# A hybrid state-space, attention and mixture-of-experts block on one core: the state-space part in chunks of 8 tokens with lag matrices

## The chip, the core and the metric

The kernel runs on one core of a Trainium2 chip. The core has five engines that issue their own instruction streams and meet at semaphores: TensorE (PE; its weight loads are listed apart as PEld), VectorE (DVE), ScalarE (ACT), GpSimd (POOL) and SyncE (SP, here only a queue of transfers). Time is device microseconds (us) of one execution, from the program's start to its end on the chip. A traced execution gives, besides its own time, a span from the first to the last instruction and every instruction with start, duration and what it waited for. All data are float32.

## What is computed

One layer on 512 tokens of width 1024. This is the reference without the expert part and its helpers:

```python
h = rms_norm(x, g_mix[layer])
proj = h @ w_in[layer]          # 1024 -> 512 (S5) + 512 (q) + 128 (k) + 128 (v) + 2048 (gates)
u_ssm, q, k, v, gate_logits = jnp.split(proj, splits, axis=-1)
q = partial_rope(rms_norm(q, q_norm[layer]), pos)
k = partial_rope(rms_norm(k, k_norm[layer]), pos)
ssm_y = s5_branch(u_ssm, ...)
attn_y = sliding_window_sink_attention(q, k, v, attn_sinks[layer])
ssm_out = ssm_y @ w_ssm_proj[layer]
attn_out = attn_y @ w_attn_proj[layer]
gates = jax.nn.sigmoid(gate_logits).reshape(bsz, s, N_BRANCHES, D_MODEL)
merged = gates[:, :, 0, :] * ssm_out + gates[:, :, 1, :] * attn_out
x = x + merged @ w_out[layer]
x = x + hierarchical_moe(rms_norm(x, g_ffn[layer]), ...)   # top 1 of 4 groups, top 2 of 8 experts
```

The state-space branch has 32 groups of 16 channels; each group has 64 complex states, 2048 in all. With A = exp(lambda * step) of a state, the branch computes

```python
# in_t = B u_t  (B: 64 x 16 complex for each group);  s_t = A * s_(t-1) + in_t
# y_t  = Re(C s_t) + D * u_t  (C: 16 x 64 complex);   y = gelu(y)
return y * jax.nn.sigmoid(y @ w_glu + b_glu)
```

## The kernel before

The program is written by hand, one instruction stream for each engine; `wait_ge` on a semaphore and the order in each stream set the order of all work. PSUM banks 0 to 7 are given out in a fixed order by `plan_banks`; `begin` waits until a bank is read, `end` marks it full. `pe` is TensorE's stream, `act`, `dve`, `pool` and `sp` those of the others.

**Head.** SP loads four row tiles of x (128 tokens each), lambda and log_step into `par` element by element, the norm gain `g1`, two 1 MB blocks of w_in (256 columns each), B and C (`bc`), two more blocks, and then 14 `late` small parameters. ACT squares the four row tiles (L663), two at a time are scaled, TensorE transposes them (L1325), and VectorE multiplies by the gain into `hT` (L913), which is h with the model width on partitions. TensorE then makes u, 512 columns, with hT as the moving operand (L1317, four products of 8 steps, 512 tokens wide), and VectorE meanwhile the exponentials, the powers and B times the discretisation factor.

**State-space part.** The 2048 states lie as 16 tiles of 128 (two groups a tile). For each tile t: two input products on TensorE (L1365, 32 rows of contraction, 512 tokens), an angle table by GpSimd (L568), VectorE and ACT (L702 to L704), a rotation of the inputs by the table (VectorE, four products; GpSimd L578 and L580 adds), two scans of 512 tokens with a real decay on VectorE (L1046, L1048), the rotation back (VectorE and GpSimd L587, L589), and two output products (L1373, L1375) of 32 columns into one quarter of bank 4, which VectorE empties after four tiles (L983, `y_of`, with D u added). `slot_work(t)` puts the rest of the projections between these tiles on TensorE: first 12 units of q, k, v (256 columns by 128 tokens, L1317), then the gate products (L1387), 12 of the 16 gate units in halves. `uT` is u with channels on partitions, `uT2` a copy of it shifted by 32 partitions.

**q and k.** ACT squares q and k of a token tile (L735), VectorE sums (`qk_sums`), takes the inverse root (`qk_rms`), ACT scales by heads (L742) and VectorE norms and rotates (`qk_norm`, L1003 among it). They are spread over state tiles 4 to 15.

**Attention and after.** After the state tiles come the transposes of q and k (L1425), a loop over 8 chunks of 64 tokens (scores L1445 as 64x64 products on two halves of the array, softmax, transposes, values) with one half gate a chunk, then the GLU product (L1317), the projections of both branches, the gates' merging, w_out, the router, and the experts. The weights of w_in pass through a `ring` of four 1 MB blocks on SP's queue; the expert weights follow on the same queue after the first of them waits for the merged branches (`merged_done`) and for buffers `slot0` to `slot2`. In the rows, `slot`, `free`, `early`, `xs`, `cst` and `gates` are buffers in SBUF and `bank` is PSUM.

## Time and profile before

| | before |
|---|---|
| median of 3 runs | 757.39 us (752.79 to 757.93) |
| the profiled execution's own time | 755.17 us |
| its span | 753.3 us, 6557 instructions |
| mean granted TensorE clock, of 1 | 0.931 |
| PE busy | 616.3 us (82%) |
| PEld busy (beside PE) | 282.7 us (38%) |
| DVE busy | 312.9 us (42%) |
| ACT busy | 152.3 us (20%) |
| POOL busy | 152.1 us (20%) |
| transfers | 145.68 MB, mean 193 GB/s |

A row of a timeline gives start (us from the span's start), duration (us; of a run of like instructions, from the first's start to the last's end), engine, source line, operation, output<-input by buffer, tile and count, and in brackets the idle time before it and what ended that. A row of the groups gives line, engine, operation, output<-input, tile and count, then busy us and the mean ns of one, then the idle time ahead of the group's instructions and what ended it. A row of busy time by stretch gives the stretch, its length, the busy us and the instruction count of each engine, the mean granted clock, the mean busy share of the 16 DMA engines, and GB/s.

### The profile page before, as it was taken

The numbers are of one execution on the slowest core, as the hardware profiler recorded it, in microseconds if no ns is written. First come the engines' busy times: TensorE is split into PE (matmuls) and PEld (weight loads), VectorE is DVE, ScalarE is ACT, GpSimd is POOL, SyncE is SP. The second block draws the span as 40 slices with busy tenths as digits, with TensorE's granted clock in tenths as the row PEclk, the third lists the DMA queues.
The fourth block names the chain that finished last, engine by engine and source line by source line (L and its number), as shares of the span: only waits on it lengthen the run. The fifth ranks groups of instructions, "written<-read, shape, count | busy, mean of one in ns | idle before, by whom it ended". The sixth has DMA issues, their size and how long they took to land.

```text
span 753.3 us, 6557 instructions
## 1 busy us (share of the span) xinstructions
PE 616.3 (82%) x2296; PEld 282.7 (38%) x2296; DVE 312.9 (42%) x612; ACT 152.3 (20%) x337; POOL 152.1 (20%) x149
## 2 busy tenths in 40 slices
PE   1199899898998979999999995689897878778740
PEld 1146566233332335544444455233332323323210
DVE  2270799889789774312321136021111111111005
ACT  4013223223144237460000122011110000010000
POOL 0000566657373510000000000221121111110000
PEclk9999899899899999999999996699998999999985
DMA  5466012111112011011329618399899999999719
GB/s 141 113 144 168 15 50 74 49 56 56 56 34 79 0 56 57 1 58 54 111 91 408 256 56 344 118 381 375 319 422 419 418 421 421 421 421 419 299 34 322
DMA packets 63044, 145.68 MB, mean 193 GB/s; under 512 B 23968, under 2 KB 41760, under 8 KB 50592
## 3 DMA queue, kind: packets, MB, share of 16 engines
q1 hardware_dynamic: 57104, 132.93, 46.5%
q0 software_dynamic: 4608, 8.40, 3.0%
q10 hardware_dynamic: 1296, 3.89, 1.5%
q8 instruction: 21, 0.34, 0.2%
q14 instruction: 15, 0.12, 0.1%
HBM read 139.75 MB, written 12.58 MB: 202 GB/s over the span
## 4 chain that ended last, share of the span: by engine, by line
PE 53%; DMA 21%; DVE 16%; SPq 3%; POOL 3%; issue 2%; ACT 2%; POOLq 0%; ACTq 0%; DVEq 0%
PE bank L1317 18%; DMA slot<-in_w_expert_up 15%; PE bank L1587 12%; PE bank L1514 7%; PE bank L1387 5%; DMA g<-in_g_mix 3%; PE bank L1613 3%; DVE free L1046 2%; PE bank L1375 1%; DMA slot<-expert_rows 1%; PE bank L1365 1%; DMA slot<-slot 1%; PE bank L1373 1%; DVE free L1048 1%; SPq L482 1%
## 5 line engine op out<-in xcount | busy, mean ns | idle before, releaser
L1587 PE MATMUL bank<-slot,gates 128*64 128x512 f32 x368 | 118.3, 663 | 24.8 <-DMA slot<-in_w_expert_up 18.3
L1387 PE MATMUL bank<-hT,ring 128*128 128x512 f32 x256 | 116.7, 607 | 0.9 <-ACT gates L655 0.9
L1587 PEld LDWEIGHTS bank<-slot,gates 128*64 128x64 f32 x368 | 37.4, 153 | 102.3 <-issue 100.4
L1387 PEld LDWEIGHTS bank<-hT,ring 128*128 128x128 f32 x256 | 47.7, 192 | 65.1 <-issue 64.0
L1264 DVE SCALAR_TENSOR_TENSOR gates<-bank,rc,gates 128x256 f32<-128x256 f32 x16 | 7.7, 484 | 133.8 <-ACT gates L833 133.8
L602 POOL COPY rc<-early 128x3 int32<-128x3 int32 (+1 forms) x16 | 3.0, 188 | 280.6 <-DVE early L1235 200.3
L1514 PE MATMUL bank<-ring,gates 128*128 128x512 f32 x128 | 55.6, 592 | 0.0
L1613 PE MATMUL bank<-slot,gates 128*64 128x512 f32 x184 | 54.8, 598 | 0.9 <-ACT gates L839 0.9
L1587 PE MATMUL bank<-ring,gates 128*64 128x512 f32 x112 | 51.0, 609 | 0.0
L1317 PE MATMUL bank<-ring,hT 128*128 128x256 f32 x192 | 45.0, 395 | 0.0
L1317 PE MATMUL bank<-slot,ring 128*128 128x512 f32 x96 | 42.8, 593 | 0.0
L1317 PEld LDWEIGHTS bank<-ring,hT 128*128 128x128 f32 x192 | 37.5, 198 | 9.8 <-issue 4.5
L568 POOL TENSOR_SCALAR slot<-cst,early 128x512 f32<-128x512 f32 x16 | 23.7, 1484 | 70.5 <-DVE slot L971 54.3
L833 ACT ACTIVATE gates<-bank 128x256 f32<-128x256 f32 x16 | 6.1, 384 | 152.4 <-PE bank L1587 152.4
L1254 DVE TENSOR_TENSOR gates<-bank,g 128x512 f32<-128x512 f32 x32 | 20.6, 686 | 39.3 <-PE bank L1572 39.3
L620 POOL DMA_INDIRECT expert_rows<-gates,to x16 | 16.1, 1008 | 98.6 <-DVE gates L1271 98.6
L1514 PEld LDWEIGHTS bank<-ring,gates 128*128 128x128 f32 x128 | 24.1, 190 | 29.2 <-issue 29.2
L1325 PE MATMUL bank<-cst,xs 128*128 128x128 f32 x32 | 7.3, 422 | 30.6 <-DVE hT L913 18.2
L1373 PE MATMUL bank<-slot,xs 128*32 128x512 f32 x32 | 18.9, 676 | 14.5 <-DVE slot L983 11.5
L1613 PE MATMUL bank<-ring,gates 128*64 128x512 f32 x64 | 29.2, 599 | 0.0
L1317 PE MATMUL bank<-free,ring 128*128 128x512 f32 x64 | 28.8, 592 | 0.0
L1317 PE MATMUL bank<-hT,ring 128*128 128x512 f32 x64 | 27.7, 593 | 1.0 <-DVE hT L913 1.0
(232 smaller groups left out, 863.5 us busy)
## 6 DMA issues: line engine op xcount, KB each, us to landing
slot<-in_w_expert_gate SPq DMA_DIRECT2D x23, 1024.0 KB, 13.4
slot<-in_w_expert_up SPq DMA_DIRECT2D x23, 1024.0 KB, 18.4
slot<-in_w_expert_down SPq DMA_DIRECT2D x23, 1024.0 KB, 20.4
ring<-in_w_in SPq DMA_DIRECT2D x13, 1024.0 KB, 5.8
ring<-in_w_expert_down SPq DMA_DIRECT2D x8, 1024.0 KB, 21.1
ring<-in_w_expert_gate SPq DMA_DIRECT2D x7, 1024.0 KB, 17.3
ring<-in_w_expert_up SPq DMA_DIRECT2D x7, 1024.0 KB, 23.1
ring<-in_w_out SPq DMA_DIRECT2D x4, 1024.0 KB, 4.9
```

Source lines behind the costliest of these rows:

```text
L482: sp.dma_start(dst, src).then_inc(par_in, 16)
L568: pool.tensor_scalar(turn, tpos, cyc[:, t:t + 1], MAGIC, ALU.mult, ALU.add).then_inc(turns, 1)
L620: pool.indirect_dma_start(yrow, bass.IndirectOffsetOnAxis(to[:, u:u + 1], 0), oe[:, u % 2, :], None, bounds_check=last_result, oob_is_err= ...
L1046: z_re = mark(dve.tensor_tensor_scan(pr[1], decay, pr[0], 0.0, ALU.mult, ALU.add))
L1254: ins = dve.tensor_tensor(xeT[:, u % 2, ks, :], tb[half][:, :].rearrange("p (k c) -> p k c", c=P), g2[:, ks].unsqueeze(2).broadcast_to([P, ...
L1264: dve.scalar_tensor_tensor(hid, gu[u % 2][:, DE:2 * DE], rc[:, u, 2:3].bitcast(F32), sg, ALU.mult, ALU.mult).then_inc(hid_done, 1)
L1317: ins = pe.matmul(dst, lhsT, rhs, start=(n == 0), stop=(n == len(pairs) - 1))
L1373: pe.matmul(b[j:j + 32, :], cw[:, t // 4, 0, j:j + 32], st_re, start=True, stop=False)
L1387: ins = pe.matmul(b[:, :], w[:, k, cols], hT[:, k, :], start=(k == 0), stop=(k == KD - 1))
L1514: ins = pe.matmul(b[:, :], mg[:, k, tt * P:(tt + 1) * P], w[:, :, k, :], start=(k == 0), stop=(k == KD - 1))
L1587: ins = pe.matmul(gu[u % 2][r, :], xeT[:, u % 2, k, r], w[h][:, :, k, :], start=(k == 0), stop=(k == KD - 1))
L1613: ins = pe.matmul(ob[half][r, :], hidT[:, j, r], w[h][:, j, half * 512:(half + 1) * 512], start=(j == 0), stop=(j == 1))
```

## The change

**Parameters.** lambda and log_step are loaded as rows of 32 groups (`rows`, `log_row`) on ACT's queue, together with the identity and the norm gain, ahead of everything; three TensorE transposes (`par`) turn them. The B and C loads (now 6) and the small parameters (now 22, of which 8 place D) leave SP's queue for GpSimd's. SP's order becomes: row tiles 0 and 1, block 2 of w_in, row tiles 2 and 3, blocks 3, 0, 1, 4 and on.

**Head.** Each row tile has its own scaling, transposes and gain; the 12 q, k, v units come first and begin while later row tiles are still being scaled. Then TensorE transposes C, and makes u in four passes of 16 products of 64 columns (two token phases side by side on the array's two column halves), so that u comes out with chunk index on partitions.

**State-space part.** Tokens are taken in 64 chunks of L = 8. VectorE makes B A^j for j = 0 to 7 (`ba`) and C A^j for j = 0 to 8 (`ca`). TensorE makes the lag matrices K_j = Re(C A^j B) (64 small products); D is added to K_0, and GpSimd's queue writes them behind a block of zeros to DRAM (`kpad`) and reads them back eight times, shifted, as a Toeplitz block for each group (`tz`, 128x128). The chunk inputs v = sum over j of B A^j u are 64 products; one scan of 64 chunk states for all 16 tiles (1024 wide) runs on VectorE, with one table of sine and cosine (`sn8`, `cs8`); and Y adds states by C A^j (64 products) to u by `tz` (32 products) in one PSUM sum, which is transposed to yT and goes through gelu as it is read. GpSimd has no arithmetic left in this part. Gates: 0 behind u, 1 to 5 behind v, 6 and 7 beside Y and its transposes, 8 to 15 whole in the attention loop.

```diff
+L = 8
+NCH = T // L
+NP = L + 1
...
-UNITS = [("qkv", n) for n in range(12)] + [("gate", n, half) for n in range(12) for half in range(2)]
-COUNTS = (3, 2, 2, 3, 2, 2, 2, 2, 2, 2, 3, 2, 3, 2, 2, 2)
...
-    blocks = [("in", c) for c in range(W_IN // COLS)]
+    blocks = [("in", c) for c in (2, 3, 0, 1, *range(4, W_IN // COLS))]
...
+            with nc.allow_non_contiguous_dma("small parameters"):
+                for dst, src in bc:
+                    pool.dma_start(dst, src).then_inc(bc_in, 16)
+                pool.wait_ge(pool_set, 2)
+                for dst, src in late:
+                    pool.dma_start(dst, src).then_inc(late_in, 16)
...
+            for q in range(4):
+                pool.dma_start(lag_rows[:, :, q, :, (L - 1) * SG:],
+                               ksb[32 * q:32 * q + SG].rearrange("p q g j h -> p q g (j h)")).then_inc(lags_out, 16)
...
+            for j in range(L):
+                pool.dma_start(tz[j * SG:(j + 1) * SG], kpad[:, :, j * SG:j * SG + P]).then_inc(tz_in, 16)
...
+            qkv_out(6)
+            qkv_out(7)
+            for tt in range(TT):
+                qkv_out(8 + tt)
+                read_out(act, ("qkv", 8 + tt))
+                if tt:
+                    act.wait_ge(sum_done, tt)
+                act.activation(sqk, qkv[:, tt, 0:640], ACT.Square).then_inc(sq_done, 1)
...
+            weighted(ba[0], (bm[0], 0), (bm[1], 1), ALU.subtract, L, 0, ST, ba_tmp)
+            order.wait()
+            weighted(ba[1], (bm[0], 1), (bm[1], 0), ALU.add, L, 0, ST, ba_tmp, ba_done)
...
+            for tt in range(TT):
+                qk_sums(tt)
+            qk_rms()
+            read_out(dve, ("cT", 1))
+            for t0 in (0, ST // 2):
+                r = slice(t0, t0 + ST // 2)
+                order.wait()
+                weighted(ca[0][:, r], (cm[0], 0), (cm[1], 1), ALU.add, NP, t0, t0 + ST // 2, ca_tmp)
+                order.wait()
+                weighted(ca[1][:, r], (cm[1], 0), (cm[0], 1), ALU.subtract, NP, t0, t0 + ST // 2, ca_tmp,
+                         ca_done if t0 else None)
+            for tt in range(TT):
+                qk_norm(tt)
...
+            for jq in range(4):
+                b = begin(("u", jq))
+                for k in range(KD):
+                    for jp in range(2):
+                        ins = pe.matmul(b[jp * NCH:(jp + 1) * NCH, :], hT[:, k, L - 1 - 4 * jp - jq::L], w_u[:, :, k, :],
+                                        start=(k == 0), stop=(k == KD - 1))
+                end(("u", jq), ins)
...
+            for t in range(ST):
+                tq, q = divmod(t, 4)
+                for ri in range(2):
+                    for g in range(2):
+                        r = slice(g * NS, (g + 1) * NS)
+                        ins = pe.matmul(kb[g][32 * q:32 * q + 32, tq * P:(tq + 1) * P], bm_wide[ri][r, t * SG:(t + 2) * SG],
+                                        ca[ri][r, t, 0:L, :], start=(ri == 0), stop=(ri == 1))
...
+                    for half in range(2):
+                        for g in range(2):
+                            o = slice(half * NCH, (half + 1) * NCH)
+                            at = 8 * half + 4 * n + t
+                            ins = pe.matmul(yb[g][o, t * P:(t + 1) * P], ug[:, 2 * at + g, :], tz[:, 2 * at + g, :],
+                                            start=False, stop=True)
```

On VectorE, behind B A^j, stand the remaining new steps: `dve.wait_ge(late_in, ...)` for all 22 small parameters, the scaling of the router weights by g_ffn, the four `qk_sums`, the root, and then `ca`, `qk_norm`, the copies of the transposed B and u, K, and the scan over chunk states.

What moves on the engines, as their streams list it. First TensorE in the middle of the state tiles of before: each pair of output products (L1373, L1375) waits for the scan, and two q, k, v units and two input products lie between pairs.

```order
L1373 MATMUL bank<-slot,xs 32x512 [waits states_done]
L1375 MATMUL bank<-slot,xs 32x512 [waits states_done]
L1365 MATMUL bank<-slot 128x512 [waits bank2_free]
L1365 MATMUL bank<-slot 128x512 [waits bank3_free]
L1317 MATMUL bank<-ring,hT 128x256 [waits ring3_loaded,bank5_free]
L1317 MATMUL bank<-ring,hT 128x256 x7
L1317 MATMUL bank<-ring,hT 128x256 [waits ring3_loaded,bank6_free]
L1317 MATMUL bank<-ring,hT 128x256 x7
```

Now TensorE's stream from the first u product to the chunk inputs: one wait for `ca_done` ahead of K takes the place of the waits for each tile's states.

```order
L1448 MATMUL bank<-ring,hT 64x512 [waits bank5_free,ring3_loaded,ring2_loaded]
L1448 MATMUL bank<-ring,hT 64x512 x15
L1448 MATMUL bank<-ring,hT 64x512 [waits bank6_free]
L1448 MATMUL bank<-ring,hT 64x512 x15
...
L1393 MATMUL bank<-hT,ring 128x512 [waits ring1_loaded,bank6_free]
L1393 MATMUL bank<-hT,ring 128x512 x7
L1464 MATMUL bank<-cst,slot 128x128 [waits bank0_free,ba_done]
...
L1482 MATMUL bank<-slot 32x128 [waits bank7_free,bank4_free,ca_done]
L1482 MATMUL bank<-slot 32x128 x63
L1497 MATMUL bank<-slot,gates 64x64 [waits bank3_free,bank2_free,bank0_free,bank1_free]
```

The second u product takes bank 6 and the third bank 7, which ACT has to empty first. On ACT's stream of before, a square of q and k (L735) stood between the table steps of a state tile.

```order
L735 ACTIVATE slot<-slot 128x640 [waits qk_sums]
L702 ACTIVATE slot<-slot 128x512 [waits state_products,rot_done]
L703 ACTIVATE slot<-slot 128x512
L704 ACTIVATE slot<-slot,cst 128x512 [waits act_order]
L696 ACTIVATE slot<-slot 128x512 [waits turns]
L655 ACTIVATE gates<-bank 128x512 [waits bank7_full]
```

Now the four squares (L696) alternate with the copies of the last four q, k, v units (L655), which empty banks 5, 6 and 7; each square but the first waits for VectorE's sum of the one before.

```order
L655 ACTIVATE slot<-bank 128x256 [waits bank7_full]
L696 ACTIVATE slot<-slot 128x640 [waits bank7_free]
L655 ACTIVATE slot<-bank 128x256 [waits bank5_full]
L696 ACTIVATE slot<-slot 128x640 [waits qk_sums,bank5_free]
L655 ACTIVATE slot<-bank 128x256 [waits bank6_full]
L696 ACTIVATE slot<-slot 128x640 [waits qk_sums,bank6_free]
L655 ACTIVATE slot<-bank 128x256 [waits bank7_full]
L696 ACTIVATE slot<-slot 128x640 [waits qk_sums,bank7_free]
```

So the copies of units 9 to 11 have come to stand behind squares that wait for VectorE. On GpSimd's stream the tables and sums of before (L568 to L589) are replaced by transfers alone:

```order
L574 DMA slot<-in_ssm_b_re 128x16x16
L574 DMA slot<-in_ssm_b_im 128x16x16
L574 DMA slot<-in_ssm_c_re 128x4x64 x2
L574 DMA slot<-in_ssm_c_im 128x4x64 x2
L577 DMA dsk<-in_ssm_d 16x4x1 [waits pool_memsets]
...
L578 DMA lag_matrices<-kT 512x1x112
L584 DMA lag_matrices<-slot 64x2x128 [waits bank7_free,bank4_free]
...
L589 DMA slot<-lag_matrices 16x32x128 [waits zero_lags_out,lags_out]
L589 DMA slot<-lag_matrices 16x32x128 x7
```

These loads stood on SP's queue before; the writes and reads of the lag matrices are new.

## Rows read from the trace of the kernel before

**Rows 1.** Busy time by stretch: two of six stretches of the span.

```profile
66.40:264.70 198.30, 183.93 (x525) 86.60 (x523) 166.22 (x211) 64.83 (x137) 109.04 (x77) 0.94 0.18 55
...
392.00:753.00 361.00, 276.77 (x1201) 118.86 (x1199) 75.67 (x184) 34.81 (x67) 38.95 (x64) 0.89 0.82 330
```

**Rows 2.** Timeline of all engines, 0 to 90 us: the start.

```profile
5.63 1.06 ACT L663 ACTIVATE hT<-xr 128x1024 f32<-128x1024 f32 x1 [3.12 <-DMA xr<-in_x]
...
33.44 5.19 DVE L913 TENSOR_TENSOR hT<-bank,g 128x512 f32<-128x512 f32 x8 [16.51 <-DMA g<-in_g_mix]
...
38.88 27.70 PE L1317 MATMUL bank<-hT,ring 128*128 128x512 f32 x64 [0.98 <-DVE hT L913]
```

**Rows 3.** Groups by line with shapes apart, PE, 0 to 460 us.

```profile
L1365 PE MATMUL bank<-slot 32*128 32x512 f32 x64 | 20.6, 722 | 2.9 <-DMA slot<-slot 2.9
L1375 PE MATMUL bank<-slot,xs 128*32 128x512 f32 x32 | 19.6, 700 | 0.3 <-POOL slot L589 0.3
L1373 PE MATMUL bank<-slot,xs 128*32 128x512 f32 x32 | 18.9, 676 | 14.5 <-DVE slot L983 11.5 <-POOL slot L587 3.0
...
L1445 PE MATMUL bank<-kT,free 64*64 64x128 f32 x112 | 7.6, 275 | 0.0
```

**Rows 4.** Timeline of PE, 60 to 200 us: a pair of units, three output products.

```profile
68.17 7.07 PE L1317 MATMUL bank<-ring,hT 128*128 128x256 f32 x32
...
142.40 1.04 PE L1373 MATMUL bank<-slot,xs 128*32 128x512 f32 x2 [3.76 <-DVE slot L983]
...
155.65 1.04 PE L1373 MATMUL bank<-slot,xs 128*32 128x512 f32 x2
...
165.61 1.04 PE L1373 MATMUL bank<-slot,xs 128*32 128x512 f32 x2
```

**Rows 5.** Timeline of DVE: small parameter steps, 512-element products, the two scans.

```profile
38.55 0.17 DVE L885 TENSOR_SCALAR early<-early 128x16 f32<-128x16 f32 x1
...
45.45 0.18 DVE L933 TENSOR_TENSOR early<-early 128x16 f32<-128x16 f32 x1
...
228.05 0.69 DVE L1056 TENSOR_TENSOR slot<-slot 128x512 f32<-128x512 f32 x1
228.65 0.68 DVE L1003 TENSOR_TENSOR slot<-slot,qkn 128x512 f32<-128x512 f32 x1
...
231.21 0.69 DVE L1034 TENSOR_TENSOR free<-bank,slot 128x512 f32<-128x512 f32 x1
...
249.80 2.27 DVE L1046 TENSOR_TENSOR_SCAN slot<-early,slot 128x512 f32<-128x512 f32 x1 [4.40 <-POOL slot L578]
...
251.99 1.19 DVE L1048 TENSOR_TENSOR_SCAN slot<-early,slot 128x512 f32<-128x512 f32 x1
```

**Rows 6.** Timeline of PE, 505 to 560 us: expert products on two column halves.

```profile
510.06 0.59 PE L1587 MATMUL bank<-free,gates 128*64 128x512 f32 x1
510.07 0.59 PE L1587 MATMUL bank<-hT,gates 128*64 128x512 f32 x1
...
516.50 0.59 PE L1587 MATMUL bank<-free,gates 128*64 128x512 f32 x1
```

**Rows 7.** Groups by line, ACT, 0 to 460 us: the squares.

```profile
L735 ACT ACTIVATE slot<-slot 128x640 f32<-128x640 f32 x4 | 2.9, 730 | 1.5 <-issue 1.5
```

**Rows 8.** Timeline of ACT: scaling by heads of one token tile.

```profile
215.77 2.48 ACT L742 ACTIVATE slot<-slot,early 128x64 f32<-128x64 f32 x10
```

**Rows 9.** Timeline of PE, 200 to 420 us: transposes, attention's start, GLU's start.

```profile
264.73 0.66 PE L1425 MATMUL bank<-cst,slot 128*128 128x128 f32 x4
...
273.20 1.57 PE L1445 MATMUL bank<-kT,free 64*64 64x64 f32 x32
...
323.28 14.00 PE L1317 MATMUL bank<-slot,ring 128*128 128x512 f32 x32
```

**Rows 10.** Groups by line, POOL: the indirect transfers that GpSimd issues.

```profile
L607 POOL DMA_INDIRECT xs<-normed_rows,rc x16 | 16.7, 1046 | 37.8 <-PE bank L1572 36.1 <-POOL rc L602 1.7
```

**Rows 11.** Timeline of SP's queue, 0 to 90 us: one load of B.

```profile
28.06 5.38 SPq L511 DMA_DIRECT2D slot<-in_ssm_b_re  x1
```

More of the change, by code:

```diff
@@ L184, in plan_banks @@
         b.take(("score", c), c % 2)
-        if c % 2 == 0:
-            b.take(("gate", 12 + c // 2))
+        b.take(("gate", 8 + c))
         b.take(("pT", c), 2 + c % 2)
@@ L507, in _ @@
             for n, (kind, c) in enumerate(blocks):
-                if n in (2, RING):
-                    with nc.allow_non_contiguous_dma("small parameters"):
-                        for dst, src in bc if n == 2 else late:
-                            sp.dma_start(dst, src).then_inc(bc_in if n == 2 else late_in, 16)
+                if n == 1:
+                    rows_of_x(2)
+                    rows_of_x(3)
                 s = n % RING
@@ new lines, in _ @@
+            heads(0)
+            heads(1)
+            for jq in range(4):
+                evac(("u", jq), u2[:, :, jq, :], pb[of[("u", jq)][0]][:, :].rearrange("p (g h) -> p g h", h=SG))
+                if jq < 2:
+                    heads(2 + jq)
+            act.wait_ge(rot8, 1)
+            act.activation(sn8, rot, ACT.Sin, scale=TWO_PI)
+            order.link(act.activation(rot, rot, ACT.Abs))
+            act.activation(cs8, rot, ACT.Sin, scale=-TWO_PI, bias=quarter).then_inc(tables, 1)
@@ new lines, in _ @@
+            dve.tensor_tensor(pr[0], pr[1], cs8, ALU.mult)
+            order.wait(z_im)
+            s_re = mark(dve.tensor_tensor(pr[2], pr[3], sn8, ALU.mult))
+            dve.tensor_tensor(pr[1], pr[1], sn8, ALU.mult)
+            s_im = mark(dve.tensor_tensor(pr[3], pr[3], cs8, ALU.mult))
+            z = [v.rearrange("p (t c) -> p t c", c=NCH)[:, :, 0:NCH - 1] for v in pr]
+            order.wait(s_re)
+            dve.tensor_tensor(st[0][:, :, 1:], z[0], z[2], ALU.subtract).then_inc(states, 1)
@@ L1066, in maxima @@
+            order.wait(s_im)
+            dve.tensor_tensor(st[1][:, :, 1:], z[1], z[3], ALU.add).then_inc(states, 1)
+            for n in range(2):
+                src = filled(dve, ("Y", 1, n))[:, :].rearrange("p (t j h) -> p t j h", j=L, h=SG)
+                dve.tensor_copy(ysb[:, n, :, :, 1, :].rearrange("p j t h -> p t j h"), src
+                                ).then_inc(free[of[("Y", 1, n)][0]], 1)
             def maxima(c):
@@ new lines, in _ @@
+            pe.wait_ge(id_in, 16)
+            turn_input(0)
+            turn_input(1)
+            tokens(0)
+            turn_input(2)
+            tokens(1)
+            pe.wait_ge(row_in, 48)
+            pe.wait_ge(rows_ready, 1)
+            b = begin(("par",))
+            for n in range(3):
+                ins = pe.transpose(b[:, n * NG:(n + 1) * NG], rows[0:NG, n, :], ident[0:NG, 0:NG])
+            end(("par",), ins)
+            turn_input(3)
+            for n in range(2, 3 * TT):
+                tokens(n)
@@ new lines, in gate @@
+            def gate(n):
+                b = begin(("gate", n))
+                w = weight("in", 5 + n // 2)
+                cols = slice((n % 2) * P, (n % 2 + 1) * P)
+                end(("gate", n), product(b[:, :], [(w[:, k, cols], hT[:, k, :]) for k in range(KD)]))
+            gate(0)
+            pe.wait_ge(ba_done, 1)
+            for q in range(4):
+                for ri in range(2):
+                    b = begin(("bT", ri, q))
+                    for t in range(4):
+                        ins = pe.transpose(b[:, t * P:(t + 1) * P], ba[ri][:, 4 * q + t].rearrange("p j h -> p (j h)"),
+                                           ident)
+                    end(("bT", ri, q), ins)
@@ new lines, in _ @@
+            gate(6)
+            for g in range(2):
+                for n in range(2):
+                    read_out(pe, ("Y", g, n))
+            for q in range(4):
+                b = begin(("yT", q))
+                half, n = divmod(q, 2)
+                o = slice(half * NCH, (half + 1) * NCH)
+                for j in range(L):
+                    ins = pe.transpose(b[:, j * NCH:(j + 1) * NCH],
+                                       ysb[o, n, j].rearrange("p t g h -> p (t g h)"), ident[o, o])
+                end(("yT", q), ins)
@@ L1421, in turn_qk @@
+            gate(7)
             def turn_qk(tt):
```

639 lines of the change are left out of this document (326 added, 313 removed).

## Prediction

> **What bounds the kernel now.** I read the busy time by stretch first, then TensorE's timeline, then the groups by line, and last the queues at the start. From 66.4 to 264.7 us, where the state-space part and the projections share the engines, TensorE is busy 183.9 of 198.3 us, with VectorE close behind at 166.2; from 392 us on the transfers carry the kernel (330 GB/s, share 0.82) [rows 1]. So every us by which the GLU products (323.28 us) start sooner should move the end by the same: the 430 us behind are the same instructions in the same order, and the expert loads wait for the merged branches, which shift along. I therefore price one instant, the start of the GLU products.
>
> Three things fill TensorE before it. It does nothing lasting until 38.88, since VectorE waits 16.51 us for the norm gain, whose transfer stands behind element-wise loads of the parameters [rows 2]. The 16 scan tiles cost it 20.6 us of input products and 18.9 and 19.6 us of output products, 59.1 us in all [rows 3]. And when it waits for VectorE (here 3.76 us for the step that empties bank 4 of y, behind a state tile) it also slows: a period of 9.96 us (155.65 to 165.61) becomes 13.25 from 142.40, so 3.3 us are lost beside the wait [rows 4].
>
> **Start.** The gain and parameter rows now go out on ACT's queue ahead of everything, and row tile 0 is scaled alone. Tile 0 lands near 5.6 us [rows 2]; a square, 11 dependent small steps at 0.2 (34 such steps take 38.55 to 45.45, [rows 5]) and the scaling give 10, transposes 12. Two row tiles, however, stand behind a 1 MB weight block, and later tiles go through the same steps; I let the third unit of 256 columns start at 27.7, after four rounds of some 4.5 us, an estimate good to 5 us. Two units take 7.07 us [rows 4]; ten more end near 63, transposing C 64. Before, this point with the 27.4 us of u also done would stand at 38.9+27.7+42.4 = 109; now 64+27.4 = 91.4: 17 us gained.
>
> **The u projection in pairs.** 64 products of 64 columns replace 32 of 128. Pairs to the two column halves run side by side: at 510.06 and 510.07 two start together, and 15 further pairs take until 516.50, 0.43 us a pair [rows 6]. Two passes of 32 pairs are 27.5 us, as the 27.70 of before [rows 2]. Nothing lost.
>
> **VectorE and ACT before u ends.** ACT now takes the sine of the step angles behind the sixth qkv tile, which TensorE ends at 27.7+4x3.54 = 41.9; with copy, table load and three small steps 44.4. VectorE then does 15 small steps (2.1), b and the powers (5.8), six instructions of 2048 elements and, for the tables, five of 1024 and ten small ones. A 512-element product takes 0.60 from start to start (228.05 to 228.65, [rows 5]), so 2.2 to 2.4 for 2048 and 1.15 for 1024: 13.5 and 7.7. That is 73.5, then the wait for the 22 late parameter transfers, which by the price below are in at 65. The first sum of squares ends at 75. ACT has squared tile 0 long ago and holds in front of tile 1's square (0.73, [rows 7]); queued behind it is the copy of the next qkv unit, whose bank the second u product needs. So TensorE, done with the first u product at 72, waits to 76.1 and loses the 3.3 of the slow stretch. Remaining u 20.6 and one gate 6.9 (16 passes of 0.43): 106.9.
>
> VectorE meanwhile: sums with ACT in turns to 80, root 2.4, twelve 1152-element instructions at 1.3 (15.5), four normings at 2.56 (228.65 to 231.21, [rows 5]): 108.3, beside ACT's four scalings of 2.48 [rows 8]. Only then does it copy the transposed B, which costs TensorE some 1.5. From 44 to 108 VectorE is thus as critical as TensorE: each us lost there is lost at the end.
>
> **The new small products.** No row shows them. 48 transposes at 0.12 (four from 264.73 take 0.49 to the next, 0.66 shown, [rows 9]) are 6, the 32 of y 4. K, chunk inputs and Y are 64, 64 and 96 products, two passes each: 448. The nearest row is the scores, 64x64 products on two halves of the array, 112 in 7.6 us, 0.068 each [rows 3]: 8.7, 8.7 and 13.1. If the tiles don't overlap, a pass of 128 columns is a quarter of a 512 pass, 0.107 [rows 6], or up to 0.12 by the transposes: 448x0.05 = +22. If four tiles overlap, Y takes half: -7. I take the scores' price.
>
> **The state scan.** VectorE has 8 products of 512, ten of 1024 or so and two scans of 1024; a scan of 512 takes 1.19 alone and 2.27 beside GpSimd, now idle (251.99 and 249.80, [rows 5]), so 2.4 each: 21 us, from the end of the chunk inputs at 131.8. Five gates, 34.5, lie over it: free by 13 us. The lag matrices go VectorE, DRAM, back, on GpSimd's queue: from 124.5, four transfers of 1.05 [rows 10], landing about 6, eight of 1.05 and landing again 6, at 149 against 166 when TensorE asks. With 512 pieces each at GpSimd's 8.2 ns (below) the eight take 34 us and are in at 175: +8.
>
> **Sum.** 106.9 + 6 + 1.5 + 8.7 + 8.7 + 34.5 = 166.3; Y 13.1, a gate 6.9, y's transposes 4, a gate 6.9, q and k transposes 1.8: 199. The attention loop took 273.20 to 323.28, 50.1 us, with eight half gates [rows 9]; eight whole ones add 27.5 and cover about 2 of its waits: 75.6. GLU starts near 275, 48 us sooner. I take 3 off for transfers at the start that share the engines with GpSimd's small pieces (one load of 2048 such pieces holds SP's queue 5.38 us, 2.6 ns a piece [rows 11]; two of these fall into the start). Gain 45: the profiled 755.17 becomes 710. The median of the runs stands 2.2 above the profiled one, so I forecast 712.
>
> **Rivals.** *The late parameters arrive late.* GpSimd now issues 28 small loads, some 13,400 pieces. Low bound: 1.05 us per transfer whatever its shape, all in by 35. High bound: an indirect one moves 128 rows in 1.046 us, 8.2 ns a piece [rows 10], all issued at 111 and landed at 117. I took per-transfer plus SP's drain, 30+35 = 65. What passes 73.5 is added one for one, because the sums, the squares and the second u product stand in one line: 90 gives 728, 105 gives 743. At 118 nothing is left of the gain. Beyond 8.3 ns a piece the kernel is **slower**: at 10 ns the last lands near 141 and the time is 779. Against it stands that the row's 1.046 us must hold a fixed part. The Trainium skill, page "SBUF — State Buffer", section "Summary: rules for kernel authors", says that descriptors made by GpSimd starve while VectorE runs in its fast two-port modes, and advises the other queues. Scan rows show that the two do slow each other [rows 5], but no row shows transfers slowed; VectorE's copies and scalar steps in that stretch are under 10 us, which would put 65 at 75 and the time at 714.
>
> *The small products run one by one*: 712+22 = 734. For it: Y changes 16 times between 64-row and 128-row products, which no row shows. The Trainium skill, page "TensorEngine Tiling (Array Packing)", section "Key Properties", states that changing the tiling mode drains the engine; at a pass's 0.28 us (the scores' mean, [rows 3]) that is about 5 us here, 717.
>
> *The start is slower*: if the small pieces go ahead of the row tiles, these come up to 10 us later, and all with them: 722.
>
> **Chances.** The forecast as laid out, within 698 to 724 (the start, a stall or a slow stretch more or less): 0.51. Serial small products, 724 to 742: 0.16. Late parameters or a slow start, up to 742: 0.13. Late parameters from 742 to 765: 0.10, of it 0.03 below 750. Slower by late parameters, past 765: 0.06. Better than 698: 0.04. So low is 712-14 (overlap of four tiles 7, no loss at the start 3, no slow stretch 3, rounded up) and high 712+30 (serial products 22 and the lag matrices 8), which leaves out 0.20. One per cent is about what a measurement here can tell from no change: faster 0.51+0.16+0.13+0.03+0.04 = 0.87, within 1% 0.07, slower 0.06.
>
> **What would show it.** GLU's first product near 275; the first qkv product near 15; u pairs 0.43 apart; K, chunk inputs and Y together near 30 us; one wait of about 4 us on the second u product, ended by ACT's copy behind the square; no wait of TensorE on the lag matrices or the states. If VectorE sits idle before the late parameters, the first rival holds, and by its length. If the stretch from GLU to the end is not 430 us long, the premise fails.

## The result and the profile after

The changed kernel takes **685.17 us** (median of 4 runs, 681.57 to 685.83) against 757.18 us (median of 4, 752.79 to 757.93): a ratio of 0.905 with a 95% interval of 0.9003 to 0.9097. The forecast was 712 us with a range of 698 to 742. So the sign was right and the size was not: the kernel is 72 us faster where 45 were forecast, and the time lies 13 us below the range.

The page of the changed kernel, its span and the busy time of each engine:

```profile
span 684.0 us, 7231 instructions
...
PE 581.9 (85%) x2755; PEld 290.9 (43%) x2755; DVE 217.9 (32%) x542; ACT 121.7 (18%) x289; POOL 66.9 (10%) x111
```

The span is 69.3 us shorter. TensorE's timeline of the changed kernel up to GLU (L1393 are all dense products, L1448 u, L1464 the transposes of B, L1482 K, L1497 the chunk inputs, L1512 and L1520 the two kinds of Y product, L1533 the transposes of y, L1561 the scores):

```profile
15.47 6.06 PE L1393 MATMUL bank<-ring,hT 128*128 128x256 f32 x16 [1.91 <-DMA ring<-in_w_in]
...
62.66 7.15 PE L1448 MATMUL bank<-ring,hT 128*64 128x512 f32 x32
74.19 22.58 PE L1448 MATMUL bank<-ring,hT 128*64 128x512 f32 x96 [4.38 <-ACT slot L655]
...
107.62 1.53 PE L1464 MATMUL bank<-cst,slot 128*128 128x128 f32 x12 [1.60 <-DVE gates L1093]
...
110.83 2.65 PE L1482 MATMUL bank<-slot 64*32 64x128 f32 x128
113.86 3.95 PE L1497 MATMUL bank<-slot,gates 128*64 128x64 f32 x128 [0.39 <-DVE slot L1098]
...
152.28 0.67 PE L1512 MATMUL bank<-slot,free 64*64 64x128 f32 x16
152.88 0.66 PE L1520 MATMUL bank<-slot 128*64 128x128 f32 x8
...
168.88 2.01 PE L1533 MATMUL bank<-cst,gates 64*128 64x64 f32 x32
...
179.63 1.56 PE L1561 MATMUL bank<-kT,free 64*64 64x64 f32 x32
...
254.25 14.00 PE L1393 MATMUL bank<-slot,ring 128*128 128x512 f32 x32
```

GLU starts at 254.25 where it started at 323.28 [rows 9], 69.0 us sooner; behind it 684.0 - 254.25 = 429.75 us are left, as before 753.3 - 323.28 = 430.0. All of the gain lies ahead of GLU and arrives at the end undiminished. What stands in the brackets is every wait of TensorE from the first dense product to the scores, 4.38 + 1.60 + 0.39 us and nothing else.

Busy time by stretch, same columns as [rows 1]; the stretches are cut at the rows above:

```profile
0.00:15.47 15.47, 3.92 (x16) 3.18 (x17) 6.19 (x26) 3.58 (x5) 14.64 (x28) 1.00 0.95 228
15.47:61.70 46.23, 46.23 (x212) 40.08 (x213) 30.92 (x113) 10.99 (x21) 5.93 (x8) 1.00 0.55 146
61.70:96.70 35.00, 30.62 (x138) 13.69 (x136) 31.06 (x49) 15.38 (x52) 0.00 (x0) 0.95 0.03 7
...
103.70:117.75 14.05, 12.06 (x306) 11.35 (x304) 10.54 (x34) 5.92 (x13) 2.14 (x4) 1.00 0.40 109
...
323.00:684.00 361.00, 277.59 (x1201) 119.23 (x1199) 75.57 (x184) 34.81 (x67) 39.00 (x64) 0.89 0.82 330
```

The stretch that transfers carry is what it was in [rows 1]: 361 us, 330 GB/s. Up to GLU, TensorE was busy 270.8 of 323.3 us before and is busy 235.5 of 254.25 now: 35.3 us less work, 33.8 us less waiting. So about half of the gain is work: the 59.1 us of scan-tile products [rows 3] became more products, but short ones, 2.65 + 3.95 + 9.53 = 16.1 us, with some 8.5 us of new transposes (of C, B, u and y) beside them. The other half is waiting: ahead of the first dense product TensorE sits idle 11.6 us where it was 31.6, and no wait on a scan is left. How the 69 us divide between the new start and the chunked state-space part no run takes apart.

The groups of the small products on TensorE, 60 to 300 us:

```profile
L1561 PE MATMUL bank<-kT,free 64*64 64x128 f32 x112 | 7.6, 275 | 0.0
L1512 PE MATMUL bank<-slot,free 64*64 64x128 f32 x128 | 5.3, 282 | 0.0
L1520 PE MATMUL bank<-slot 128*64 128x128 f32 x64 | 5.3, 285 | 0.0
L1497 PE MATMUL bank<-slot,gates 128*64 128x64 f32 x128 | 4.0, 223 | 0.4 <-DVE slot L1098 0.4
L1482 PE MATMUL bank<-slot 64*32 64x128 f32 x128 | 2.6, 273 | 0.0
```

The mean of one pass is nearly the same everywhere (223 to 285 ns); what differs, by the experiments below, is how many run at a time. The scores cost 7.6/112 = 0.068 us a pass, as in [rows 3]; K costs 2.65/128 = 0.021, the chunk inputs 0.031, Y's state products 0.041 and its lag products 0.083.

VectorE's timeline (L959 is the first step behind the sine, L1003 the products for B A^j, L1072 the first step behind the wait for the 22 late parameters, L1040 a sum of squares, L1093 the copies of transposed B, L1125 the scan, L1138 the last step of the states):

```profile
43.56 0.17 DVE L959 TENSOR_TENSOR early<-early 128x16 f32<-128x16 f32 x1 [7.91 <-ACT early L688]
...
50.94 4.50 DVE L1003 TENSOR_TENSOR slot<-slot,kT 128x2048 f32<-128x2048 f32 x2
...
71.57 0.17 DVE L1072 TENSOR_SCALAR bgh<-bgl 128x4 f32<-128x4 f32 x1
...
73.90 0.82 DVE L1040 TENSOR_REDUCE early<-slot 128x10 f32<-128x640 f32 x1 [0.86 <-ACT slot L696]
...
106.87 1.29 DVE L1093 COPY gates<-bank 128x512 f32<-128x512 f32 x2
...
125.21 2.29 DVE L1125 TENSOR_TENSOR_SCAN gates<-xs,gates 128x1024 f32<-128x1024 f32 x1
...
135.24 1.20 DVE L1138 TENSOR_TENSOR free<-gates 128x1008 f32<-128x1008 f32 x1
```

No wait stands at L1072: the late parameters had long landed, since GpSimd issues the last of its 28 loads just before 20.75 (L578 below is the next thing on its queue):

```profile
20.75 0.65 POOL L578 DMA_DIRECT2D lag_matrices<-kT  x1
...
120.09 5.01 POOL L589 DMA_DIRECT2D slot<-lag_matrices  x8 [2.13 <-DMA lag_matrices<-slot]
```

And ACT shows what ends the wait on u: the square of tile 1 (L696) waits for VectorE's first sum, and the copy (L655) that empties the bank stands behind it.

```profile
73.13 0.74 ACT L696 ACTIVATE slot<-slot 128x640 f32<-128x640 f32 x1 [17.75 <-DVE early L1040]
73.77 0.37 ACT L655 ACTIVATE slot<-bank 128x256 f32<-128x256 f32 x1
```

### The profile page after: what moved, and what is told of

Same layout as the page of the kernel before. It is cut to its first block, busy times and chain, and to the rows that moved or that the text cites. A ratio compares the mean times of both kernels' runs of the same rounds, so it can differ in the third digit from the quotient of the medians.

```text
span 684.0 us, 7231 instructions
## 1 busy us (share of the span) xinstructions
PE 581.9 (85%) x2755; PEld 290.9 (43%) x2755; DVE 217.9 (32%) x542; ACT 121.7 (18%) x289; POOL 66.9 (10%) x111
## 4 chain that ended last, share of the span: by engine, by line
PE 62%; DMA 20%; DVE 12%; issue 2%; SPq 1%; ACT 1%; POOLq 0%; POOL 0%; DVEq 0%; ACTq 0%
PE bank L1393 30%; DMA slot<-in_w_expert_up 16%; PE bank L1703 13%; PE bank L1630 8%; PE bank L1729 3%; DVE slot L1003 3%; DMA ring<-in_w_in 2%; DVE slot L1010 1%; PE bank L1561 1%; PE bank L1688 1%; DMA slot<-expert_rows 1%; PE bank L1401 1%; PE bank L1586 1%; PE bank L1512 1%; PE bank L1520 1%
## 5 line engine op out<-in xcount | busy, mean ns | idle before, releaser
L1393 PE MATMUL bank<-hT,ring 128*128 128x512 f32 x256 | 113.1, 597 | 0.0
L1703 PEld LDWEIGHTS bank<-slot,gates 128*64 128x64 f32 x368 | 37.3, 154 | 102.1 <-issue 100.3
L1393 PEld LDWEIGHTS bank<-hT,ring 128*128 128x128 f32 x256 | 47.6, 190 | 57.9 <-issue 57.8
L1393 PE MATMUL bank<-ring,hT 128*128 128x256 f32 x192 | 44.4, 394 | 1.9 <-DMA ring<-in_w_in 1.9
L1393 PE MATMUL bank<-slot,ring 128*128 128x512 f32 x96 | 42.8, 593 | 0.0
L1393 PEld LDWEIGHTS bank<-ring,hT 128*128 128x128 f32 x192 | 37.9, 199 | 7.8 <-issue 2.3
L1448 PE MATMUL bank<-ring,hT 128*64 128x512 f32 x128 | 29.7, 625 | 4.4 <-ACT slot L655 4.4
L841 ACT ACTIVATE gates<-bank 128x256 f32<-128x256 f32 x16 | 6.1, 384 | 152.9 <-PE bank L1703 152.9
L655 ACT ACTIVATE gates<-bank 128x512 f32<-128x512 f32 x22 | 13.0, 597 | 96.8 <-PE bank L1393 85.9
L1393 PE MATMUL bank<-free,ring 128*128 128x512 f32 x64 | 28.8, 592 | 0.0
L1393 PEld LDWEIGHTS bank<-slot,ring 128*128 128x128 f32 x96 | 18.2, 190 | 22.7 <-issue 22.7
L1729 PEld LDWEIGHTS bank<-slot,gates 128*64 128x64 f32 x184 | 15.6, 136 | 28.6 <-issue 25.7
```

What stands on the lines that cost most here:

```text
L655: act.activation(dst, src, func, **kw).then_inc(free[b], 1)
L1393: ins = pe.matmul(dst, lhsT, rhs, start=(n == 0), stop=(n == len(pairs) - 1))
L1448: ins = pe.matmul(b[jp * NCH:(jp + 1) * NCH, :], hT[:, k, L - 1 - 4 * jp - jq::L], w_u[:, :, k, :], start=(k == 0), stop=(k == KD - 1))
L1703: ins = pe.matmul(gu[u % 2][r, :], xeT[:, u % 2, k, r], w[h][:, :, k, :], start=(k == 0), stop=(k == KD - 1))
L1729: ins = pe.matmul(ob[half][r, :], hidT[:, j, r], w[h][:, j, half * 512:(half + 1) * 512], start=(j == 0), stop=(j == 1))
```

## Experiments

**The theory.** The prediction priced every small product by the scores, which use two parts of TensorE's array (rows 0 to 63 with columns 0 to 63, and the other diagonal part). Theory 1: products that fall on different parts run together, and K (two row halves by four column quarters, 8 parts), Y's state products (4 parts) and the others are cheap because neighbours fall on different parts. Theory 2: the price belongs to the shape of the product, whatever stands beside it. The order of the products tells them apart.

### One column quarter of K at a time

```diff
-            for t in range(ST):
+            for t in [4 * tq + q for q in range(4) for tq in range(4)]:
                 tq, q = divmod(t, 4)
```

> The 64 lag products in another order: all tiles of one column quarter, then the next, so that neighbours no longer fall on different quarters of the array; the same products and the same sums. Theory 1 (products on different parts of the array run together, and the price of 0.021 us comes from that): with two parts left, 128 passes at the scores' 0.068 us, so the group takes 8.7 us instead of 2.65 and the kernel 691. Theory 2 (the price comes from the small product itself, whatever its neighbours): 2.65 us as in the changed kernel, 685.

Measured: 691.19 us (690.33 to 692.05), ratio to before 0.9145 (0.911 to 0.918). The group of K:

```profile
L1482 PE MATMUL bank<-slot 64*32 64x128 f32 x128 | 6.0, 270 | 0.0
```

The same 128 passes, each 270 ns long, take 5.98 us instead of 2.65, only because neighbours share two parts. The price is that of the neighbourhood, as theory 1 has it. GLU starts 3.3 us later (257.59), as K is 3.3 longer; the rest of the 6 us in the time lies behind GLU or in the spread of the runs. The size was expected too high: 5.98/128 = 0.047 a pass, where the scores' 0.068 also holds a gap at each group of 16 (worked out below). It is even less than a whole pass of 0.107 on two parts (0.054); perhaps one quarter's last passes run beside the first of the next, which no run shows by itself.

### Y's state products, half by half

```diff
-                    for ri in range(2):
-                        for half in range(2):
+                    for half in range(2):
+                        for ri in range(2):
                             for g in range(2):
```

> In Y the state products of one 64-row half of the output come first, then those of the other, so that neighbours share two parts of the array where the changed kernel gives four in turn; the same products. Theory 1 (overlap of parts): 16 passes take 0.9 (the halves overlap at their seam) to 1.1 us (two parts, as the scores) instead of 0.60, Y grows from 9.5 by 2.4 to 4 us, the kernel 687.5 to 689. Theory 2 (price by shape): 0.60, 685.

Measured: 685.47 us (684.18 to 686.76). The groups are those of the changed kernel to 0.1 us:

```profile
L1512 PE MATMUL bank<-slot,free 64*64 64x128 f32 x128 | 5.4, 282 | 0.0
L1520 PE MATMUL bank<-slot 128*64 128x128 f32 x64 | 5.3, 285 | 0.0
```

By itself this speaks for theory 2, or against the test: only 16 passes were reordered, and K's order had moved 32. The next run takes a block of 48.

### Y's two halves one after the other

```diff
-                for t in range(4):
-                    for ri in range(2):
...
-                        for half in range(2):
...
+                for half in range(2):
+                    o = slice(half * NCH, (half + 1) * NCH)
+                    for t in range(4):
+                        at = 8 * half + 4 * n + t
...
```

> Y in two blocks of work: all products of one 64-row half of the output (48 passes), then all of the other, where the last run only swapped neighbours within 16 passes. Theory 1 (parts of the array run together, but TensorE looks only some passes ahead, between the 16 of the last run and the 32 of one quarter of K): two parts at most for the state products, one for the lag products, so a step t takes about 0.87 us a half and Y some 14 us instead of 9.5; the kernel 689.5. Theory 2 (price by shape): Y 9.5, the kernel 685.

Measured: 694.73 us (694.47 to 694.99), ratio 0.9198 (0.9165 to 0.9231), above the interval of the changed kernel (0.9003 to 0.9097). The two groups:

```profile
L1514 PE MATMUL bank<-slot,free 64*64 64x128 f32 x128 | 10.5, 282 | 0.0
L1517 PE MATMUL bank<-slot 128*64 128x128 f32 x64 | 10.4, 285 | 0.0
```

Both double: Y takes 18.63 us instead of 9.53, and the kernel 9.6 us more. But this order also doubles the changes between the 64-row and the 128-row form, from 16 to 32, so by itself the run could as well mean a fixed price for each group between two changes. Its groups (8 and 4 passes) take 0.58 us each:

```profile
152.97 0.65 PE L1514 MATMUL bank<-slot,free 64*64 64x128 f32 x8
153.55 0.65 PE L1517 MATMUL bank<-slot 128*64 128x128 f32 x4
```

The scores of the changed kernel rule the fixed price out. They are products of the same 64x64 form, 16 passes a group, on two parts:

```profile
188.62 1.09 PE L1561 MATMUL bank<-kT,free 64*64 64x128 f32 x16
189.64 7.13 PE L1393 MATMUL bank<-hT,ring 128*128 128x512 f32 x16
```

From start to the next start, 16 passes on two parts take 1.02 us, 16 on four parts 0.60 (152.28 to 152.88), 8 on two parts 0.58. So it is the parts that decide: 8, 4 and 4 rounds of 0.107 (a quarter of the 0.43 of a 512-column pass, [rows 6]), and in all three some 0.16 us beside them, worked out and not seen as a row. Theory 2 falls. My 14 us were too few because I let the groups run on without this gap, which stands 16 times in the changed kernel and 32 times here: of the 9.1 us that Y grew, some 2.6 are gaps and the rest rounds. The Trainium skill, page "TensorEngine Tiling (Array Packing)", section "Key Properties", states that a change of mode drains the engine; the gap agrees with it, at 0.16 us where the prediction allowed 0.28.

### ACT's copies ahead of its squares

The other question is what the wait on u costs, and whether VectorE's chain is as critical as the prediction said.

```diff
-            qkv_out(6)
-            qkv_out(7)
+            for n in range(6, 3 * TT):
+                qkv_out(n)
             for tt in range(TT):
-                qkv_out(8 + tt)
                 read_out(act, ("qkv", 8 + tt))
```

> ACT copies all q, k, v units before it squares the first tile, so that no copy stands behind VectorE's sums. Theory 1 (from 44 to 108 us VectorE is as critical as TensorE): the wait of 4.38 us on the second u pass is gone and u ends 6 us sooner, but TensorE then waits some 8 us for VectorE's copies of the transposed B, which still begin at 106.9; the kernel stays at 684 to 685.5. Theory 2 (the wait on u is the loss): 6.4 us sooner (4.4 of wait and 2.0 of the slower stretch), 679.

Measured: 685.82 us (684.48 to 687.29), no gain. TensorE:

```profile
62.40 20.88 PE L1447 MATMUL bank<-ring,hT 128*64 128x512 f32 x96
85.94 8.85 PE L1447 MATMUL bank<-ring,hT 128*64 128x512 f32 x32 [2.65 <-ACT free L655]
...
107.32 2.82 PE L1463 MATMUL bank<-cst,slot 128*128 128x128 f32 x12 [3.29 <-DVE gates L1092]
109.93 3.62 PE L1472 MATMUL bank<-cst,free 128*128 128x128 f32 x16
```

The wait on the second u pass is gone, and it comes back twice: 2.65 us on the fourth pass (ACT's copy of the first stands behind its scalings, which wait for VectorE's root) and 3.29 us on VectorE's copies of B, each with a slower stretch behind it (8.85 for 32 passes instead of 7.15, at a mean granted clock of 0.81; 3.62 for 16 transposes instead of 1.91, at 0.51, about the lower level of 1.2 GHz). A wait taken away beside a chain that is just as late buys nothing.

### The sine two copies earlier

```diff
-            for n in range(6):
+            for n in range(4):
                 qkv_out(n)
...
-            qkv_out(6)
+            for n in range(4, 7):
+                qkv_out(n)
```

> ACT takes the sine of the step angles behind the fourth q, k, v copy instead of the sixth, so VectorE's wait of 7.91 us (35.5 to 43.6) shrinks to some 2.4 and its whole chain comes 5.6 us sooner; the sums then come in time for the second u pass. Theory 1 (VectorE's chain is critical): both the wait on u and its slow stretch go, TensorE waits some 2.4 us for the copies of B, K starts 5.6 us sooner, the kernel 679.5. Theory 2 (VectorE's chain is not critical, only ACT's order on u): the sums still come after the u copies need them, less than 2 us, 683 to 685.

Measured: 680.39 us (677.72 to 681.40), ratio 0.8991 (0.8959 to 0.9022). VectorE and TensorE:

```profile
37.77 0.17 DVE L960 TENSOR_TENSOR early<-early 128x16 f32<-128x16 f32 x1 [2.07 <-ACT early L688]
```

```profile
62.71 27.75 PE L1449 MATMUL bank<-ring,hT 128*64 128x512 f32 x128
...
101.77 2.03 PE L1465 MATMUL bank<-cst,slot 128*128 128x128 f32 x12 [2.05 <-DVE gates L1094]
...
147.90 0.67 PE L1513 MATMUL bank<-slot,free 64*64 64x128 f32 x16
```

VectorE's chain is 5.8 us earlier (37.77 for 43.56), u runs through in 27.75 us, and Y begins 4.4 us sooner; a wait of 2.05 for VectorE's copies is left. The interval of the time just touches that of the changed kernel (0.9003 to 0.9097); it is these rows that show the gain. So it was VectorE's lateness that held u, and VectorE was late because ACT took the sine behind two copies that it could have done later.

### One gate ahead of the transposes of B, without and with the early sine

```diff
             gate(0)
+            gate(1)
             pe.wait_ge(ba_done, 1)
...
-            for n in range(1, 6):
+            for n in range(2, 6):
                 gate(n)
```

The banks and ACT's copies move with it.

> Gate 1 ahead of the transposes of B, without the early sine. Theory 1 (the wait on u stays; what the gate covers is the 1.60 us for VectorE's copies and its 0.39 behind): u as in the changed kernel, then no wait until Y, 2 us sooner, 683. Theory 2 (gate 1 is wanted as cover for the scan): a wait on the states, 685 or more.

Measured: 684.66 us (682.01 to 685.83); by time this can't be told from the changed kernel. In the trace GLU starts at 252.49 instead of 254.25, 1.8 us sooner: the wait of 1.60 us is gone, the 0.39 stays, and no wait on the states came up, as theory 1 has it but for the 0.39. With the early sine:

> The early sine, and gate 1 of the projections moved from behind the chunk inputs to behind gate 0, ahead of the transposes of B, where TensorE waited for VectorE. Theory 1 (what is left there is VectorE's lead time, and the scan has 15 us of cover to spare): no wait from u to Y, Y begins near 144 instead of 152.3 (147.9 with the early sine alone), the kernel 677. Theory 2 (the scan's cover is needed: states come late when one gate less lies over it): a wait on the states of some 5 us takes its place, 681.

Measured: 675.93 us (674.86 to 678.89), ratio 0.8955 (0.8919 to 0.8991). Y begins at 144.22, and from u to Y TensorE waits 0.39 us in all. Theory 1.

### How far that goes: three gates ahead

The same edit with `range(1, 4)` ahead and `range(4, 6)` behind.

> As the run with the early sine and one gate ahead, but with gates 1 to 3 ahead, so that only gates 4 and 5 (13.8 us) lie over VectorE's 18.5 us from the last chunk input to the states. Theory 1 (the scan costs nothing as long as the gates behind it outlast 18.5 us): chunk inputs end near 130.3, Y waits for the states until 149 instead of starting at 144.2, and a slower stretch of 1 to 2 us follows; the kernel 681 to 683. Theory 2 (the scan is so short that two gates cover it): 676.

Measured: 692.30 us (688.45 to 694.68). Theory 1 was right about the scan, and the time missed by 10 us, since something else ended last:

```profile
148.38 0.70 PE L1519 MATMUL bank<-slot,free 64*64 64x128 f32 x8 [3.71 <-DVE free L1141]
149.41 0.71 PE L1519 MATMUL bank<-slot,free 64*64 64x128 f32 x8 [0.33 <-DVE free L1143]
159.15 1.12 PE L1527 MATMUL bank<-slot 128*64 128x128 f32 x8 [9.03 <-DMA slot<-lag_matrices]
```

The states come at 149 as expected, and 9.03 us later the lag matrices. Their way through DRAM takes from K's end at 126.65 to 159.15, 32.5 us, and it needs more cover than the scan's 18.5. GpSimd's queue in the same run:

```profile
128.71 2.35 POOL L586 DMA_DIRECT2D lag_matrices<-slot  x4 [107.48 <-DVE slot L1110]
134.04 5.01 POOL L591 DMA_DIRECT2D slot<-lag_matrices  x8 [2.98 <-DMA lag_matrices<-slot]
```

Issuing is 7.4 us of it; the reads take from 134.04 until 159.15. It is the transfers themselves that are slow: from 140 to 155 us the 16 engines of transfer are busy throughout (mean share 1.03), nearly all of it with these reads, and move only 93 GB/s, where the stretch of the expert weights moves 330 at a share of 0.82. Each read fills 16 of the 128 partitions, 512 bytes at a time; which of the two makes it slow no run here tests. In the changed kernel Y asks 39 us after K's end (113.5 to 152.9), so nothing shows there. With one gate ahead Y asks 32.8 us after it (112.06 to 144.82), and still no wait shows. There the last read is issued at 123.1 and no transfer of the lag matrices takes more than 20.4 us to land, so they are in by 143.5, 1.3 us before Y asks: that is about where the cover ends.

### The small loads behind the first weight block

```diff
+            pool.wait_ge(ring_in[0], 16)
             with nc.allow_non_contiguous_dma("small parameters"):
                 for dst, src in bc:
                     pool.dma_start(dst, src).then_inc(bc_in, 16)
```

In the changed kernel the first product waits for its weight block until 15.47. The view of the transfers of the first 15.5 us has these queues (packets, MB, share of the 16 engines' time; q1 carries the row tiles and weights, q0 GpSimd's loads):

```profile
q1 hardware_dynamic: 1469, 2.64, 62.8%
q0 software_dynamic: 438, 0.79, 27.5%
```

> GpSimd issues its 28 small loads only when the first block of w_in has landed. Theory 1 (their pieces hold the engines of transfer in the first 15 us, 27.5% of their time, and so delay the block on which the first product waits): the first q, k, v product starts 2 to 3 us sooner (then it is the transposed row tile that decides, near 13), all else with it; 682.5. Theory 2 (the loads hide behind the larger ones): first product at 15.5, the kernel 685; slower if the small parameters now come late, past 71.5, which VectorE would show as a wait for transfers.

Measured: 682.50 us (681.42 to 683.89), ratio 0.9037 (0.9008 to 0.9066). The first product:

```profile
13.08 4.92 PE L1394 MATMUL bank<-ring,hT 128*128 128x256 f32 x16
```

It starts 2.4 us sooner, the first two units take 4.92 instead of 6.06 us, and GLU starts 3.7 us sooner (250.58). The interval of the time overlaps that of the changed kernel; the trace is what shows it.

### The loads back on the sync queue

B and C go back behind the second weight block and the small parameters behind the fourth, as before the change:

```diff
+                if n in (2, RING):
+                    if n == RING:
+                        sp.wait_ge(pool_set, 2)
+                    with nc.allow_non_contiguous_dma("small parameters"):
+                        for dst, src in bc if n == 2 else late:
+                            sp.dma_start(dst, src).then_inc(bc_in if n == 2 else late_in, 16)
...
```

> B, C and the small parameters go back to the sync queue, at the places that they had before the change (behind the second weight block, and behind the fourth). Theory 1 (the move to GpSimd's queue is part of the gain): the queue is busy with them until near 45 us, so the weight block for the ninth unit, wanted at 48, lands some 3 to 6 us late, and the kernel is 688 to 691. Theory 2 (the move gives nothing): the block lands in time; 682 to 685, as the start then has fewer pieces in its way.

Measured: 683.00 us (682.74 to 683.71), ratio 0.9041 (0.9016 to 0.9066); the first product starts at 13.18 and GLU at 250.98, both as with the later loads. Theory 2: moving these loads to GpSimd's queue is no part of the gain, and issued there at the very start they cost the 2.3 and 3.3 us by which the first product and GLU are later in the changed kernel.

### The three edits together

> The three edits that gained, together: early sine, gate 1 ahead of the transposes of B, GpSimd's loads behind the first weight block. Theory 1 (the start, the wait on u and the wait for VectorE's copies are three separate losses in one line): the gains add up, 675.9 - 2.7 = 673.2. Theory 2 (with the start sooner, VectorE's chain or the small parameters become the next bound): a wait of VectorE for transfers, or of TensorE for VectorE, takes some of it back, 675 to 676.

Measured: **673.61 us** (671.06 to 675.35, 5 runs), ratio to before 0.8934 (0.8912 to 0.8956). The interval lies below that of the changed kernel (0.9003 to 0.9097). In its trace GLU starts at 243.00, 11.3 us sooner than in the changed kernel, and from the first product at 13.83 to GLU TensorE waits twice, 0.38 and 0.62 us. The three losses stood in one line, and their gains add up to within 0.4 us: at GLU the sine and the gate together won 8.0 us (246.21 in their run), the loads 3.7, all three 11.3. The time alone would not rule out the 675 of theory 2; these rows do.

## Why the prediction missed its size, step by step

**The premise held.** The stretch behind GLU is 429.75 us; 430 was used. Of the kernels here it was 426 to 431.

**The start and u came as worked out.** The third unit was put at 27.7 and starts at 27.16, closer than an estimate "good to 5 us" could promise, so partly by luck; C's transposes end near 62.7 where 64 was forecast. The stall on the second u pass came with its mechanism: ACT's copy behind the square behind VectorE's first sum, at 74.19 (76.1 forecast) after 4.38 us (4.1 forecast; with its own 64 + 6.9 = 70.9 for the end of the first pass, where it says 72, it would have been 5.2). The slow stretch behind it (granted clock 0.95 over 61.7 to 96.7, 1.00 on both sides) cost 22.58 - 20.88 = 1.7 us, not 3.3 (20.88 is what 96 passes take without a wait, in the copies-first run). Gate 0 ends at 103.7 instead of 106.9: 3.2 us of the miss.

**VectorE's chain held** to 1.4 us: 108.3 forecast, 106.87 measured, as did "each us lost there is lost at the end" (the copies-first run lost what it gained, the early sine won 5). But the sine was taken as given at 44.4; that it could stand two copies earlier, worth 4.8 us, the prediction did not ask.

**The step that failed is "I take the scores' price"** for K, the chunk inputs and Y. Forecast and measured, in us:

| | forecast | measured | parts of the array in turn |
|---|---|---|---|
| K, 128 passes | 8.7 | 2.65 | 8 |
| chunk inputs, 128 passes of 64 columns | 8.7 | 3.95 | 2 |
| Y, 128 and 64 passes | 13.1 | 9.53 | 4 and 2 |
| transposes of y, 32 of 64 columns | 4 | 1.9 | 1 |
| sum | 34.5 | 18.0 | |

These 16.5 us and the 3.2 ahead of them, with 1.0 in the attention loop (74.6 for 75.6), are the 20.75 us by which GLU came sooner than the forecast's 275. Three things were in the program and not in the sum. Neighbours on other parts of the array run together: the run on K (2.65 to 5.98) shows it, and for Y the run with its halves apart beside the row of the scores. The chunk inputs and y's transposes move 64 columns where the rows behind their prices (the scores and the transposes at 0.12) move 128, which halves them. And the scores' 0.068 holds 0.16 us of gap for each group of 16 passes, 0.010 a pass, which the long runs of K and of the chunk inputs don't pay; this and the 64 columns are worked out from rows, no run changes them. The prediction named four parts for Y as a gain of 7 and left K's eight out; bounded by a whole pass divided by the parts, K goes down to 128 x 0.107 / 8 = 1.7, the chunk inputs to 128 x 0.053 / 2 = 3.4 and y's transposes to 2, some 14 us together below what the low end of 698 had taken. A low end of 684 would have held the time, if barely. The Trainium skill, page "TensorEngine Tiling (Array Packing)", section "Key Properties", also states that different tiles load weights and multiply in parallel, and its "Available Configurations" list eight tiles for the 64x32 form of K; the runs agree (0.021 us a pass against 0.047 when two are left). The prediction took from that section only the rule that spoke against the change.

**The 3 us taken off for shared transfers** were a real cost (2.4 us, by the run with the later loads), but the start as estimated already ended where the measured one ended with the loads in it, so they were counted twice. With these, 20.75 + 3 = 23.75 of the 24.3 us between the forecast gain of 45 and the span's 69.3 are accounted for; the rest is rounding.

**The rivals.** The late parameters did not come late: all 28 loads were issued by 20.75, 0.7 us each, not 1.05 and not by the piece, and VectorE found them there at 71.57. The 65 us that the sum assumed was far off, without consequence, since it stayed below 73.5. The Trainium skill, page "SBUF — State Buffer", section "Summary: rules for kernel authors", states that descriptors made by GpSimd starve beside VectorE's fast modes; no run here shows it, since until 20.75 VectorE has little to do but small steps. Serial small products fell with the price. The start was no slower than forecast, though the small loads did hold the first product back by 2.4 us. **The scan and lag matrices** cost nothing, as forecast, but for the lag matrices the margin was smaller than worked out: in the run with three gates ahead they take 32.5 us from K's end, and 30.4 from the first write's issue (128.71), where 24.5 were forecast from there. The term that was too small is "landing again 6" for the eight reads, which took up to 20.7; issuing, at 0.63 each, was cheaper than the 1.05 taken.

## What to carry to other kernels

A price for small products is worth little without the parts of the array on which they and their neighbours fall: count the passes, the columns moved and the parts in turn, take a whole pass divided by the parts as the low bound, and add a gap for each change of form (here 0.16 us). When TensorE waits for an engine that waits for another, follow the chain to its first avoidable wait (here ACT's sine), for the wait nearest to TensorE may give nothing when taken away alone. And before a cover is spent on something else, price everything that lies under it: here the lag matrices needed 32 us of it, the scan only 18.

## What the runs showed of the hardware that was not expected

The order of products decides their price only beyond some distance: rearranging 16 passes changed nothing (Y's state products, 5.3 and 5.4 us), rearranging blocks of 32 and 48 did (K 2.65 to 5.98, Y 9.53 to 18.63, of it 2.6 by the added changes of form). Eight transfers of 256 KB on GpSimd's queue, issued in 5 us, took some 25 us until the last had landed (134.04 to 159.15), with the engines of transfer busy all the while at 93 GB/s, while each kind of GpSimd's small loads at the start landed within a median of 5.7 to 9.7 us.
